# Expert products on unsplit float32 weights, with three sets of weight buffers

## The chip, the cores and the metric

The kernel runs on one core of a Trainium2 chip. Its time is the device time of one execution in microseconds. TensorE is written PE, VectorE DVE, ScalarE ACT, GpSimd POOL, and SyncE SP, the engine that issues most of the transfers.

## The reference

Two layers work on 512 latent and 256 context tokens of width 1024. Layer 0 runs a bidirectional state-space scan and a neighbourhood attention side by side, layer 1 a grouped-query attention. Each layer ends with the same kind of mixture of experts, and this is what the change touches:

```
xn2 = rmsnorm(h) * (1 + scale) + shift                  # 768 rows in layer 0, 512 in layer 1
router: sigmoid scores, one of 8 groups, two of its 4 experts for each row
for each of 32 experts:
    hid = silu(rows @ w_gate[e]) * (rows @ w_up[e])     # (n,1024) @ (1024,512), twice
    out = hid @ w_down[e]                               # (n,512) @ (512,1024)
h += gate * (weighted sum of each row's two outputs)
```

Everything is float32. Gate, up and down matrix of an expert have 2 MB each, so that a layer reads 32 x 6.29 MB of expert weights.

## The kernel before

The program is a row of stages with a barrier between any two, and in a stage each engine runs its own list of instructions with hand-written semaphore waits. A mixture of experts is five stages (`moe`, L1829): `norm_stage` (L234), `router_stage` (L1255), `experts_stage` (L1498), `more_blocks_stage` (L1691, which does nothing unless an expert has over 128 rows) and `combine_stage` (L1790).

**Norm.** SP issues the loads of gains and shifts, then those of expert 0's weights (`first_expert`, L1832), and behind them, as each tile of 128 rows is ready, its store to DRAM. DVE writes a tile with two instructions (L325, L329) into one of two buffers, and waits for the store of the tile two before (L324). PE transposes the tile, ACT copies it to `xT` for the router.

**Experts.** One block of at most 128 rows for each expert. POOL gathers the expert's rows from DRAM with an indirect transfer (L1488) into one buffer `xb` and scatters the results (L1494) from one buffer `yo`; its list has the scatter of e, then the gather of e+3. Gate and up weights are not multiplied as they are: ACT copies each half matrix, rounded, to `_hi` (L1609), DVE takes the remainder to `_lo` (L1657), and PE forms three products of the parts, high x high, high x low and low x high (`split_products`, L1465, records at L1472). The rows are split in the same way (L1614, L1662). The down matrix is multiplied unsplit, in float32 (L1599). PE's order in iteration e is: gate of e+1, transposes of the hidden values of e (L1585), up of e+1, transposes of the rows of e+2 (L1561), down of e. The row index of a matrix is cut as `(k p)`: partition p holds rows p, 128+p, ..., so that a partition's runs in DRAM are 2 KB long (gate, up) or 4 KB (down).

**Buffers.** There is one raw buffer for gate and one for up, each with a split copy, and two for down. SP loads half a matrix at a time, 1 MB, in the order gate, up, down; the load of a gate or up half waits until DVE has split the half before it, that of a down half until PE has used it (L1523 to L1529). All waits stand in SP's one list.

Of the kernel before, what the change touches and what calls it, by code (L numbers as in the profile page):

```python
# [233 lines left out]
def norm_stage(k, src, tiles, g_row, mod, xT, scratch, rows_out=None, out=None, prefetch=None,  # L234
               split=None):
# [27 lines left out]
    with k.stage() as block:  # L263
# [34 lines left out]
        def _(dve):  # L298
# [19 lines left out]
            for i, t in enumerate(tiles):  # L318
                cond = (0 if t < LT else 1) if mod else 0
                if i >= 2:  # L320
                    if turning:
                        dve.wait_ge(turned, i - 1)
                    if dst is not None:
                        dve.wait_ge(stored[i % 2], 16 * (i // 2))  # L324
                last = dve.scalar_tensor_tensor(out=xn[:, i % 2, :], in0=src(t), scalar=stat[:, 2, i:i + 1],  # L325
                                                in1=gains[:, cond, :], op0=ALU.mult, op1=ALU.mult)
                if mod:
                    link(last)
                    last = dve.tensor_tensor(xn[:, i % 2, :], xn[:, i % 2, :], shifts[:, cond, :], ALU.add)  # L329
# [925 lines left out]
def router_stage(k, T, r):  # L1255
# [153 lines left out]
def moe_views(k):  # L1409
# [4 lines left out]
    raw = k.overlay("expert_raw", k.results_at, 3 * W)  # L1414
    parts = k.overlay("expert_parts", k.big_at, 4 * W, F32R)
    second = k.overlay("expert_down", k.big_at + 4 * W, W)
    rows = k.overlay("expert_rows", k.big_at + 6 * W, 2 * D)
# [4 lines left out]
    for i, (nm, kk) in enumerate((("wg", KD), ("wu", KD), ("wd", DE // P))):  # L1422
        r[nm] = tiles(raw, i * W, kk, W // kk)
        if nm != "wd":
            r[nm + "_hi"], r[nm + "_lo"] = [tiles(parts, (2 * i + j) * W, kk, W // kk) for j in range(2)]
    r["down"] = [r["wd"], tiles(second, 0, DE // P, 2 * DE)]
    r["xb"], r["yo"] = rows[:, 0:D], rows[:, D:2 * D]
    r["hid"] = k.negb[:, 0:DE]
# [5 lines left out]
    turned = k.overlay("expert_rows_T", k.misc_at + 32 + 2 * NE, 4 * D, F32R)  # L1434
    r["xT"] = [[tiles(turned, (2 * s + j) * D, KD, P) for j in range(2)] for s in range(2)]
    hidden = k.overlay("expert_hidden_T", k.big_at + 6 * W + 2 * D, DE)
    r["hT"] = tiles(hidden, 0, DE // P, P)
# [3 lines left out]

    r["w_in"] = {n: [k.nc.alloc_semaphore(f"{n}{p}_in_{k.n_sems}") for p in range(2)] for n in KINDS[:2]}
    r["down_in"] = [[k.nc.alloc_semaphore(f"down{s}{p}_in_{k.n_sems}") for p in range(2)] for s in range(2)]
# [4 lines left out]
KINDS = ("wg", "wu", "wd")  # L1448


def load_piece(k, layer, r, eng, n, p, e):

    src = k.io[{"wg": "moe_w_gate", "wu": "moe_w_up", "wd": "moe_w_down"}[n]]
    w = (src[layer, bass.ds(e, 1)] if not isinstance(e, int) else src[layer, e:e + 1])
    half = r[n].shape[1] // 2
    dst = r["down"][e % 2] if n == "wd" else r[n]
    landed = r["down_in"][e % 2][p] if n == "wd" else r["w_in"][n][p]
    eng.dma_start(dst[:, p * half:(p + 1) * half, :],
                  w.rearrange("a (k p) n -> p (a k) n", p=P)[:, p * half:(p + 1) * half, :]).then_inc(landed, 16)
# [38 lines left out]
def experts_stage(k, layer, T, r):  # L1498
# [4 lines left out]
    hi_ok = {n: k.sem(f"{n}_high") for n in KINDS[:2]}  # L1503
    lo_ok = {n: k.sem(f"{n}_low") for n in KINDS[:2]}
    used = {n: k.sem(f"{n}_prod") for n in KINDS}
    x_in, y_out, cleared = k.sem("rows_in"), k.sem("pair_rows_out"), k.sem("rows_cleared")
    x_turned, xhi_ok, xT_ok, silu_ok, hid_ok = (k.sem("rows_T"), k.sem("rows_T_high"), k.sem("rows_T_low"),
                                                k.sem("gate_silu"), k.sem("hidden"))
    h_turned, hT_ok, y_ok = k.sem("hidden_T"), k.sem("hidden_T_copied"), k.sem("y_copied")

    def piece(ap, p):
        half = ap.shape[1] // 2
        return ap[:, p * half:(p + 1) * half]

# [3 lines left out]
    with k.stage() as block:  # L1518
        k.stage_sems += [s for n in KINDS[:2] for s in r["w_in"][n]] + r["down_in"][0] + r["down_in"][1]

        @block.sync
        def _(sp):
            def load(n, e):  # L1523
                for p in range(2):
                    if n != "wd":
                        sp.wait_ge(lo_ok[n], 2 * e - 1 + p)
                    elif e >= 2:
                        sp.wait_ge(used[n], 2 * e - 3 + p)
                    load_piece(k, layer, r, sp, n, p, e)  # L1529

            load("wg", 1)
            load("wu", 1)
            load("wd", 1)
            for e in range(NE):
                if e + 2 < NE:
                    load("wg", e + 2)
                    load("wu", e + 2)
                    load("wd", e + 2)

        @block.gpsimd  # L1540
        def _(pool):
            pool.memset(r["xb"], 0.0).then_inc(cleared, 1)
            pool.wait_ge(cleared, 1)
            for e in range(NE + 2):
                if e < NE:
                    if e >= 1:
                        pool.wait_ge(x_turned, e)
                    gather_rows(k, pool, r["xb"], r["idxs"][:, e, :]).then_inc(x_in, 16)
                if e >= 2:
                    pool.wait_ge(y_ok, e - 1)  # L1550
                    scatter_rows(k, pool, T, r["yo"], r["idxs"][:, e - 2, :]).then_inc(y_out, 16)
            pool.wait_ge(y_out, 16 * NE)

        @block.tensor
        def _(pe):
            def turn_rows(e):
                pe.wait_ge(x_in, 16 * e + 16)
                if e >= 1:
                    pe.wait_ge(xT_ok, e)
                for kk in range(KD):  # L1560
                    tr = pe.transpose(k.ps[:, 4 + kk // 4, (kk % 4) * P:(kk % 4 + 1) * P],  # L1561
                                      r["xb"][:, kk * P:(kk + 1) * P], k.ident)
                tr.then_inc(x_turned, 1)

            def gate_up(n, e):
                for p in range(2):
# [11 lines left out]
            for e in range(NE):  # L1578
# [5 lines left out]
                for kk in range(DE // P):  # L1584
                    tr = pe.transpose(k.ps[:, 6, kk * P:(kk + 1) * P], r["hid"][:, kk * P:(kk + 1) * P], k.ident)  # L1585
# [8 lines left out]
                for p in range(2):  # L1594
                    pe.wait_ge(r["down_in"][e % 2][p], 16 * (e // 2 + 1))
                    for half in range(2):
                        c = slice(half * 512, (half + 1) * 512)
                        for kk in range(p * DE // P // 2, (p + 1) * DE // P // 2):
                            mm = pe.matmul(k.ps[:, 2 + half, :], r["hT"][:, kk, :], r["down"][e % 2][:, kk, c],  # L1599
                                           start=(kk == 0), stop=(kk == DE // P - 1))  # L1600
                    mm.then_inc(used["wd"], 1)

        @block.scalar
        def _(act):
            def high(n, p, e):
                act.wait_ge(r["w_in"][n][p], 16 * (e + 1))
                if e >= 1:
                    act.wait_ge(used[n], 2 * e - 1 + p)
                act.activation(piece(r[n + "_hi"], p), piece(r[n], p), ACT.Copy).then_inc(hi_ok[n], 1)  # L1609

            def high_rows_T(e):

                act.wait_ge(x_turned, e + 1)
                act.activation(r["xT"][e % 2][0], x_ps, ACT.Copy).then_inc(xhi_ok, 1)  # L1614

            def copy_y(e):
                act.wait_ge(used["wd"], 2 * e + 2)
                if e >= 1:
                    act.wait_ge(y_out, 16 * e)
                act.activation(r["yo"], k.ps[:, 2:4, :].rearrange("p a n -> p (a n)"), ACT.Copy).then_inc(y_ok, 1)  # L1620

            def silu(e):
                act.wait_ge(used["wg"], 2 * e + 2)
                if e >= 1:
                    act.wait_ge(h_turned, e)
                act.activation(r["hid"], k.ps[:, 0, :], ACT.Silu).then_inc(silu_ok, 1)

            high("wg", 0, 0)
            high_rows_T(0)
            for n, p, e in (("wg", 1, 0), ("wu", 0, 0), ("wu", 1, 0)):  # L1630
                high(n, p, e)
            high_rows_T(1)
            high("wg", 0, 1)
            silu(0)
            for n, p in (("wg", 1), ("wu", 0), ("wu", 1)):
                high(n, p, 1)
            for e in range(NE):
                if e >= 1:
                    copy_y(e - 1)
                if e + 2 < NE:  # L1640
# [480 lines left out]
```

## Time and profile before

| | us |
|---|---|
| runs (3) | 3686.86, 3703.32, 3704.09; median 3703.32 |
| the profiled execution | 3696.23, its span 3694.4 |
| PE busy in the span | 3045.5 |
| DVE busy | 1706.9 |
| ACT busy | 1334.2 |

The page gives busy time by engine, the span in 40 slices, and groups of instructions. A row of the timeline has the start in us, the duration in us, the engine, the line, the operation, its output and inputs, how many are merged in the row (x), and in brackets the idle time before it and what ended it. PE runs its matrix products in a pipeline, so a row's duration holds the last one's tail; the distance between starts is what one costs. PEclk or "PEclk" in the tables is the granted clock of PE as a share of 2.4 GHz: 0.50 is its lower level of 1.2 GHz.

### The profile page before, as it was taken

The numbers are of one execution on the slowest core, as the hardware profiler recorded it, in microseconds if no ns is written. First come the engines' busy times: TensorE is split into PE (matmuls) and PEld (weight loads), VectorE is DVE, ScalarE is ACT, GpSimd is POOL, SyncE is SP. The second block draws the span as 40 slices with busy tenths as digits, with TensorE's granted clock in tenths as the row PEclk, the third lists the DMA queues.
The fourth block names the chain that finished last, engine by engine and source line by source line (L and its number), as shares of the span: only waits on it lengthen the run. The fifth ranks groups of instructions, "written<-read, shape, count | busy, mean of one in ns | idle before, by whom it ended". The sixth has DMA issues, their size and how long they took to land. (4 is left out here: it accounts for less than half of the span.)

```text
span 3694.4 us, 30418 instructions
## 1 busy us (share of the span) xinstructions
PE 3045.5 (82%) x11814; PEld 2044.6 (55%) x11822; DVE 1706.9 (46%) x2036; ACT 1334.2 (36%) x1697; POOL 242.8 (7%) x184
## 2 busy tenths in 40 slices
PE   7788996689978887649999999385998469999993
PEld 2277673578844444546666666173445446666662
DVE  6742636232145454325555545336554345455553
ACT  5521331211133333105545445222442145454542
POOL 0000002100000000011111111000000011111110
PEclk9988758899987777859999999685999589999997
DMA  8910001022110101318888898310001368888893
GB/s 312 329 48 6 1 1 46 17 80 64 40 37 17 19 15 39 126 37 312 310 325 319 312 327 318 145 46 13 1 1 40 123 239 315 324 317 317 315 326 133
DMA packets 295695, 564.31 MB, mean 153 GB/s; under 512 B 64867, under 2 KB 79563, under 8 KB 295499
## 3 DMA queue, kind: packets, MB, share of 16 engines
q1 hardware_dynamic: 276479, 541.31, 41.4%
q0 software_dynamic: 19072, 21.05, 1.6%
q8 instruction: 95, 1.56, 0.2%
q14 instruction: 49, 0.40, 0.0%
HBM read 566.99 MB, written 41.44 MB: 165 GB/s over the span
## 5 line engine op out<-in xcount | busy, mean ns | idle before, releaser
L1657 DVE TENSOR_TENSOR expert_parts<-expert_raw,expert_parts 128x2048 fp32r<-128x2048 f32 x256 | 585.5, 2289 | 634.0 <-ACT expert_parts L1609 633.5
L1472 PE MATMUL ps<-expert_parts,expert_rows_T 128*128 128x512 f32 x3072 | 758.7, 403 | 62.5 <-issue 56.4
L1609 ACT ACTIVATE expert_parts<-expert_raw 128x2048 fp32r<-128x2048 f32 x256 | 488.2, 1910 | 646.4 <-DMA expert_raw<-in_moe_w_gate_dram 509.9
L1472 PEld LDWEIGHTS ps<-expert_parts,expert_rows_T 128*128 128x128 f32 x3072 | 573.5, 190 | 239.8 <-issue 101.4
L1599 PE MATMUL ps<-expert_down,expert_hidden_T 128*128 128x512 f32 x512 | 225.4, 593 | 2.5 <-ACT expert_rows L1620 2.4
L1599 PE MATMUL ps<-expert_raw,expert_hidden_T 128*128 128x512 f32 x512 | 225.0, 592 | 0.0
L1128 PE MATMUL ps<-xt,work 128*128 128x512 f32 x384 | 215.6, 721 | 1.8 <-ACT xt L1170 1.8
L347 PE MATMUL ps<-const,work 128*128 128x128 f32 x224 | 53.6, 420 | 185.0 <-DVE work L329 158.4
L1116 PE MATMUL ps<-const,misc 128*128 128x128 f32 x832 | 144.7, 315 | 59.9 <-ACT xt L1170 59.3
L1494 POOL DMA_INDIRECT pairs<-expert_rows,misc x64 | 118.8, 1856 | 1119.8 <-ACT expert_rows L1620 1119.8
L1116 PEld LDWEIGHTS ps<-const,misc 128*128 128x128 f32 x832 | 111.8, 163 | 123.0 <-issue 104.7
L1106 PE MATMUL ps<-work 64*128 64x512 f32 x256 | 165.6, 731 | 12.7 <-ACT misc L1151 10.3
L1599 PEld LDWEIGHTS ps<-expert_down,expert_hidden_T 128*128 128x128 f32 x512 | 94.8, 190 | 110.5 <-issue 107.6
L1599 PEld LDWEIGHTS ps<-expert_raw,expert_hidden_T 128*128 128x128 f32 x512 | 94.9, 190 | 107.3 <-issue 107.1
L1128 PEld LDWEIGHTS ps<-xt,work 128*128 128x128 f32 x384 | 86.9, 235 | 119.5 <-issue 112.3
L347 PEld LDWEIGHTS ps<-const,work 128*128 128x128 f32 x224 | 43.1, 220 | 196.2 <-DVE work L329 167.8
L1472 PE MATMUL ps<-mod_parts,cond_parts 128*2 128x512 f32 x576 | 136.9, 401 | 17.3 <-DVE mod_parts L482 17.3
L1196 DVE TENSOR_REDUCE misc<-ps 128x1 f32<-128x768 f32 (+1 forms) x96 | 74.6, 777 | 144.4 <-PE ps L1107 144.0
L1170 ACT ACTIVATE xt<-ps 128x768 f32<-128x768 f32 x128 | 102.8, 804 | 83.0 <-PE ps L1116 82.2
L1472 PE MATMUL ps<-x_high,naqkv_parts 128*128 128x256 f32 (+1 forms) x512 | 125.4, 337 | 4.1 <-DVE naqkv_parts L482 4.1
L1561 PE MATMUL ps<-const,expert_rows 128*128 128x128 f32 x512 | 69.1, 279 | 69.7 <-DMA expert_rows<-rows,misc 69.3
L482 DVE TENSOR_TENSOR mod_parts<-mod_raw,mod_parts 128x2048 fp32r<-128x2048 f32 x48 | 109.8, 2292 | 27.8 <-DMA results<-in_b_mod_dram 14.3
(296 smaller groups left out, 4378.6 us busy)
## 6 DMA issues: line engine op xcount, KB each, us to landing
expert_raw<-in_moe_w_gate_dram SPq DMA_DIRECT2D x128, 1024.0 KB, 9.6
expert_raw<-in_moe_w_up_dram SPq DMA_DIRECT2D x128, 1024.0 KB, 14.1
expert_raw<-in_moe_w_down_dram SPq DMA_DIRECT2D x64, 1024.0 KB, 4.8
expert_down<-in_moe_w_down_dram SPq DMA_DIRECT2D x64, 1024.0 KB, 4.8
mod_raw<-in_w_mod_dram SPq DMA_DIRECT2D x48, 1024.0 KB, 5.8
naqkv_raw<-in_ab_w_in_dram SPq DMA_DIRECT2D x24, 512.0 KB, 3.5
work<-pairs SPq DMA_DIRECT2D x20, 512.0 KB, 9.1
work<-mods SPq DMA_DIRECT2D x16, 512.0 KB, 7.0
```

Source lines behind the costliest of these rows:

```text
L347: tr = pe.transpose(k.ps[:, 2 * (i % 2) + kk // 4, (kk % 4) * P:(kk % 4 + 1) * P], xn[:, i % 2, kk * P:(kk + 1) * P], k.ident)
L482: dve.tensor_tensor(slot(low_ring, c), slot(raw_ring, c), slot(high_ring, c).bitcast(F32), ALU.subtract).then_inc(lo_ok, 1)
L1106: pe.matmul(k.ps[:, 2 * (n % 2), :], qT(h, u), kT(h, 0, N_LAT), start=True, stop=True)
L1116: tr = pe.transpose(k.ps[:, 4 + kt // 4, (kt % 4) * P:(kt % 4 + 1) * P], prob_of(n)[:, kt * P:(kt + 1) * P], k.ident)
L1128: mm = pe.matmul(k.ps[:, 6 + i % 2, 0:src.shape[1]], vv(h, kt + (LT if is_ctx else 0)), src, start=(kt == 0), stop=(kt == keys - 1))
L1170: act.activation(dst, src, ACT.Copy).then_inc(pt_ok, 1)
L1196: dve.tensor_reduce(s[:, 1:2], scores_ps(n), AX.X, ALU.max, negate=True).then_inc(mx_done, 1)
L1472: mm = pe.matmul(out, stat[a], move[b], start=(first and i == 0), stop=(last and i == 2))
L1494: return pool.indirect_dma_start(out=k.pairs, out_offset=bass.IndirectOffsetOnAxis(ap=idx[:, 1:2], axis=0), in_=src, in_offset=None, bound ...
L1599: mm = pe.matmul(k.ps[:, 2 + half, :], r["hT"][:, kk, :], r["down"][e % 2][:, kk, c], start=(kk == 0), stop=(kk == DE // P - 1))
L1609: act.activation(piece(r[n + "_hi"], p), piece(r[n], p), ACT.Copy).then_inc(hi_ok[n], 1)
L1657: dve.tensor_tensor(piece(r[n + "_lo"], p), piece(r[n], p), piece(r[n + "_hi"], p).bitcast(F32), ALU.subtract).then_inc(lo_ok[n], 1)
```

## The change

Gate and up weights are multiplied as they arrive, unsplit, in float32, as down was. The copies and subtractions that made the parts are gone, for the rows too, which ACT copies once. The space gives three full sets of weight buffers (`slots`); a load of matrix n of expert e waits until PE has used that of expert e-3. A load is a whole matrix, 2 MB, cut as `(p k)`: partition p takes rows 8p to 8p+7 (down: 4p to 4p+3), a run of 16 KB. To match, the rows of the normalised stream are written permuted (L325, L329 with strided operands) and so are the SwiGLU values, and the router's weights are cut the same way. `xb`, `yo` and `hid` have two buffers each. The prefetch in the norm stage takes the weights of experts 0 and 1. POOL's order stays (scatter of e, then gather of e+3), and DVE now copies the transposed hidden values.

```diff
@@ norm_stage, DVE
+                if interleaved:
+                    last = dve.scalar_tensor_tensor(out=xn[:, i % 2, :].rearrange("p (k q) -> p q k", k=KD),
+                                                    in0=src(t).rearrange("p (q k) -> p q k", k=KD),
+                                                    scalar=stat[:, 2, i:i + 1],
+                                                    in1=gains[:, cond, :].rearrange("p (q k) -> p q k", k=KD),
+                                                    op0=ALU.mult, op1=ALU.mult)
...
+                    if interleaved:
+                        x3 = xn[:, i % 2, :].rearrange("p (k q) -> p k q", k=KD)
+                        last = dve.tensor_tensor(x3, x3, shifts[:, cond, :].rearrange("p (q k) -> p k q", k=KD), ALU.add)
@@ router_stage, SP
-            sp.dma_start(rw, io["router_w"].rearrange("(k p) e -> p k e", p=P)).then_inc(rw_in, 16)
+            sp.dma_start(rw, io["router_w"].rearrange("(p k) e -> p k e", p=P)).then_inc(rw_in, 16)
@@ moe_views
+    homes = (("expert_a", k.results_at), ("expert_b", k.work_at + 9312), ("expert_c", k.big_at))
...
+def load_weight(k, layer, r, eng, n, e):
+    src = k.io[{"wg": "moe_w_gate", "wu": "moe_w_up", "wd": "moe_w_down"}[n]]
+    eng.dma_start(r["slots"][e % SLOTS][n], src[layer, e:e + 1].rearrange("a (p k) n -> p (a k) n", p=P))\
+        .then_inc(r["w_in"][e % SLOTS][n], 16)
@@ experts_stage
+                if e >= SLOTS:
+                    sp.wait_ge(used[n], e - SLOTS + 1)
+                load_weight(k, layer, r, sp, n, e)
+
+            for e in range(2, NE):
+                load("wg", e)
+                load("wu", e)
+                load("wd", e)
+
+        @block.gpsimd
+        def _(pool):
+            def gather(e):
+                if e >= 2:
+                    pool.wait_ge(x_turned, e - 1)
+                gather_rows(k, pool, r["xbs"][e % 2], r["idxs"][:, e, :]).then_inc(x_in[e % 2], 16)
+
+            for xb in r["xbs"]:
+                pool.memset(xb, 0.0).then_inc(cleared, 1)
+            pool.wait_ge(cleared, 2)
+            gather(0)
+            gather(1)
             for e in range(NE):
                 if e + 2 < NE:
+                    gather(e + 2)
+                pool.wait_ge(y_ok, e + 1)
+                scatter_rows(k, pool, T, r["yos"][e % 2], r["idxs"][:, e, :]).then_inc(y_out[e % 2], 16)
+            for s in range(2):
+                pool.wait_ge(y_out[s], 16 * (NE // 2))
...
+            def weights_in(n, e):
+                pe.wait_ge(r["w_in"][e % SLOTS][n], 16 * (e // SLOTS + 1))
+
             def gate_up(n, e):
-                for p in range(2):
-                    pe.wait_ge(lo_ok[n], 2 * e + 1 + p)
-                    for kk in range(p * KD // 2, (p + 1) * KD // 2):
-                        mm = split_products(pe, k.ps[:, 0 if n == "wg" else 1, :], [x[:, kk, :] for x in r["xT"][e % 2]],
-                                            (r[n + "_hi"][:, kk, :], r[n + "_lo"][:, kk, :]), kk == 0, kk == KD - 1)
-                    mm.then_inc(used[n], 1)
+                weights_in(n, e)
+                for kk in range(KD):
+                    mm = pe.matmul(k.ps[:, 0 if n == "wg" else 1, :], r["xT"][e % 2][:, kk, :],
+                                   r["slots"][e % SLOTS][n][:, kk, :], start=(kk == 0), stop=(kk == KD - 1))
+                mm.then_inc(used[n], 1)
@@ experts_stage, ACT
+            def copy_rows_T(e):
+                act.wait_ge(x_turned, e + 1)
+                act.activation(r["xT"][e % 2], x_ps, ACT.Copy).then_inc(xT_ok, 1)
+
+            def silu(e):
+                act.wait_ge(used["wg"], e + 1)
+                if e >= 2:
+                    act.wait_ge(h_turned, e - 1)
+                act.activation(r["hids"][e % 2].rearrange("p (k q) -> p q k", k=DE // P),
+                               k.ps[:, 0, :].rearrange("p (q k) -> p q k", k=DE // P), ACT.Silu).then_inc(silu_ok, 1)
...
+            for e in range(NE):
+                if e + 1 < NE:
+                    silu(e + 1)
+                if e + 2 < NE:
+                    copy_rows_T(e + 2)
+                copy_y(e)
@@ experts_stage, DVE
+            for e in range(NE):
                 dve.wait_ge(silu_ok, e + 1)
+                dve.wait_ge(used["wu"], e + 1)
+                hid = r["hids"][e % 2].rearrange("p (k q) -> p k q", k=DE // P)
+                dve.tensor_tensor(hid, hid, k.ps[:, 1, :].rearrange("p (q k) -> p k q", k=DE // P), ALU.mult)\
+                    .then_inc(hid_ok, 1)
+                dve.wait_ge(h_turned, e + 1)
+                dve.tensor_copy(r["hT"], h_ps).then_inc(hT_ok, 1)
@@ moe
+    def first_experts(sp):
+        for e in range(2):
+            for n in KINDS:
+                load_weight(k, layer, r, sp, n, e)
```

## Rows read from the trace of the kernel before

**Rows 1.** The page's first two parts: busy us by engine; GB/s in 40 slices.

```profile
PE 3045.5 (82%) x11814; PEld 2044.6 (55%) x11822; DVE 1706.9 (46%) x2036; ACT 1334.2 (36%) x1697; POOL 242.8 (7%) x184
...
GB/s 312 329 48 6 1 1 46 17 80 64 40 37 17 19 15 39 126 37 312 310 325 319 312 327 318 145 46 13 1 1 40 123 239 315 324 317 317 315 326 133
```

**Rows 2.** Table by stretch, both expert stages: length, busy us, PEclk, DMA share, GB/s.

```profile
1700.00:2290.00 590.00, 558.48 (x2141) 374.73 (x2142) 304.54 (x169) 292.24 (x225) 84.58 (x57) 0.99 0.88 319
3020.00:3600.00 580.00, 553.91 (x2150) 372.77 (x2149) 302.55 (x168) 291.46 (x224) 81.48 (x57) 1.00 0.89 320
```

**Rows 3.** Timeline of one expert's period in layer 0, PE, SP, ACT and POOL.

```profile
1911.17 5.85 PE L1472 MATMUL ps<-expert_parts,expert_rows_T 128*128 128x512 f32 x24
1911.28 1.03 ACT L1620 ACTIVATE expert_rows<-ps 128x1024 f32<-128x1024 f32 x1 [1.56 <-PE ps L1599]
1911.69 1.02 SPq L1458 DMA_DIRECT2D expert_raw<-in_moe_w_gate_dram  x2
1913.11 1.05 POOL L1494 DMA_INDIRECT pairs<-expert_rows,misc  x1 [17.19 <-ACT expert_rows L1620]
1914.46 1.02 POOL L1488 DMA_INDIRECT expert_rows<-rows,misc  x1 [0.31 <-issue]
1916.86 0.60 PE L1585 MATMUL ps<-const,negb 128*128 128x128 f32 x4
1917.21 5.86 PE L1472 MATMUL ps<-expert_parts,expert_rows_T 128*128 128x512 f32 x24
1922.90 1.04 PE L1561 MATMUL ps<-const,expert_rows 128*128 128x128 f32 x8
1923.78 7.03 PE L1599 MATMUL ps<-expert_down,expert_hidden_T 128*128 128x512 f32 x16
```

**Rows 4.** Groups of instructions by line: count, busy us, mean ns, idle before.

```profile
L1472 PE MATMUL ps<-expert_parts,expert_rows_T 128*128 128x512 f32 x3072 | 758.7, 403 | 62.5 <-issue 56.4 <-DVE expert_rows_T L1662 4.7 <-DVE expert_parts L1657 1.1
L1599 PE MATMUL ps<-expert_raw,expert_hidden_T 128*128 128x512 f32 x512 | 225.0, 592 | 0.0
```

**Rows 5.** Timeline, first gate and last down product of each expert stage.

```profile
1665.46 7.40 PE L1472 MATMUL ps<-expert_parts,expert_rows_T 128*128 128x512 f32 x24 [2.37 <-DVE expert_rows_T L1662]
...
2329.23 7.10 PE L1599 MATMUL ps<-expert_down,expert_hidden_T 128*128 128x512 f32 x16 [1.21 <-ACT expert_rows L1620]
...
2982.83 7.48 PE L1472 MATMUL ps<-expert_parts,expert_rows_T 128*128 128x512 f32 x24 [2.37 <-DVE expert_rows_T L1662]
...
3634.41 7.11 PE L1599 MATMUL ps<-expert_down,expert_hidden_T 128*128 128x512 f32 x16 [1.21 <-ACT expert_rows L1620]
```

**Rows 6.** Waits, us in total, times, longest: ACT (1800 to 2200), SP (span).

```profile
ACT expert_parts L1609 <- DMA expert_raw<-in_moe_w_gate_dram: 168.8, 39, 9.2
...
SPq L1458 <- PE ps L1599: 907.6, 120, 15.3
```

**Rows 7.** Timeline of layer 0's norm stage: DVE's idle time before the third tile.

```profile
1565.49 1.28 DVE L325 SCALAR_TENSOR_TENSOR work<-stream,misc,work 128x1024 f32<-128x1024 f32 x1 [9.49 <-DMA rows<-work]
1566.81 1.22 DVE L329 TENSOR_TENSOR work<-work 128x1024 f32<-128x1024 f32 x1
```

**Rows 8.** Table by stretch, as in rows 2, while the norm stage's loads run.

```profile
1541.00:1562.00 21.00, 3.94 (x16) 3.14 (x16) 7.39 (x7) 7.55 (x12) 0.00 (x0) 0.50 1.01 388
```

**Rows 9.** Router timeline: DVE on 192 elements, contiguous, then steps of four.

```profile
1606.80 0.36 DVE L1377 TENSOR_TENSOR work<-work 128x192 f32<-128x192 f32 x1
1607.20 0.49 DVE L1379 TENSOR_REDUCE work<-work 128x24 f32<-128x192 f32 x1
```

**Rows 10.** The gathers (L1488): us from issue to landing, least, median and most.

```profile
DMA to landing us min/median/max: 3.2/8.0/9.7
```

**Rows 11.** Timeline: layer 0's first gather, and the transposes that it released.

```profile
1653.01 2.67 POOL L1488 DMA_INDIRECT expert_rows<-rows,misc  x1 [0.85 <-POOL expert_rows L1542]
1654.79 13.87 SPq L1458 DMA_DIRECT2D expert_raw<-in_moe_w_gate_dram  x2
...
1661.12 1.97 PE L1561 MATMUL ps<-const,expert_rows 128*128 128x128 f32 x8 [34.87 <-DMA expert_rows<-rows,misc]
```

More of the change, by code:

```diff
@@ L234, in norm_stage @@
 def norm_stage(k, src, tiles, g_row, mod, xT, scratch, rows_out=None, out=None, prefetch=None,
-               split=None):
+               split=None, interleaved=False):
     nc = k.nc
@@ L1413, in moe_views @@
     W = KD * DE
[L1414 to L1417, printed above, removed]
     def tiles(ap, at, kk, n):
         return ap[:, at:at + kk * n].rearrange("p (k n) -> p k n", k=kk)
[L1422 to L1428, printed above, removed]
+    homes = (("expert_a", k.results_at), ("expert_b", k.work_at + 9312), ("expert_c", k.big_at))
+    r["slots"] = []
+    for nm, at in homes:
+        raw = k.overlay(nm, at, 3 * W)
+        r["slots"].append({n: tiles(raw, i * W, KD if n != "wd" else DE // P, DE if n != "wd" else 2 * DE)
+                           for i, n in enumerate(KINDS)})
+    for n in KINDS:
+        r[n] = r["slots"][0][n]
+    out = k.overlay("expert_out", k.work_at + 6144, 2 * D + 2 * DE)
+    r["yos"] = [out[:, s * D:(s + 1) * D] for s in range(2)]
+    r["hids"] = [out[:, 2 * D + s * DE:2 * D + (s + 1) * DE] for s in range(2)]
     m = k.misc
@@ L1448 @@
 KINDS = ("wg", "wu", "wd")
-def load_piece(k, layer, r, eng, n, p, e):
+SLOTS = 3
+def load_weight(k, layer, r, eng, n, e):
     src = k.io[{"wg": "moe_w_gate", "wu": "moe_w_up", "wd": "moe_w_down"}[n]]
[L1454 to L1459, printed above, removed]
+    eng.dma_start(r["slots"][e % SLOTS][n], src[layer, e:e + 1].rearrange("a (p k) n -> p (a k) n", p=P))\
+        .then_inc(r["w_in"][e % SLOTS][n], 16)
 THREE = ((0, 0), (0, 1), (1, 0))
@@ L1518, in experts_stage @@
     with k.stage() as block:
-        k.stage_sems += [s for n in KINDS[:2] for s in r["w_in"][n]] + r["down_in"][0] + r["down_in"][1]
+        k.stage_sems += [s for slot in r["w_in"] for s in slot.values()]
         @block.sync
@@ L1593, in _ @@
                 pe.wait_ge(hT_ok, e + 1)
[L1594 to L1601, printed above, removed]
+                weights_in("wd", e)
@@ L1603, in _ @@
+                for half in range(2):
+                    c = slice(half * 512, (half + 1) * 512)
+                    for kk in range(DE // P):
+                        mm = pe.matmul(k.ps[:, 2 + half, :], r["hT"][:, kk, :], r["slots"][e % SLOTS]["wd"][:, kk, c],
+                                       start=(kk == 0), stop=(kk == DE // P - 1))
+                mm.then_inc(used["wd"], 1)
         @block.scalar
         def _(act):
[L1605 to L1609, printed above, removed]
@@ L1830, in moe @@
     r = moe_views(k)
-    def first_expert(sp):
-        for n in KINDS:
-            for p in range(2):
-                load_piece(k, layer, r, sp, n, p, 0)
+    def first_experts(sp):
+        for e in range(2):
+            for n in KINDS:
+                load_weight(k, layer, r, sp, n, e)
     norm_stage(k, lambda t: k.h[:, t, :], range(T), k.io["norm2_g"][layer:layer + 1, :], (layer, 4, 3), k.xT,
-               k.rw[:, 0:8 * D], rows_out=k.rows, prefetch=first_expert)
+               k.rw[:, 0:8 * D], rows_out=k.rows, prefetch=first_experts, interleaved=True)
     router_stage(k, T, r)
```

136 lines of the change are left out of this document (29 added, 107 removed).

## The prediction

> **What bounds the kernel now.** I read the slices of the page first, then a table by stretch, then one expert's timeline, then the waits. The slices [rows 1] show two long plateaus in which 310 to 326 GB/s are moved: they are the two expert stages, and the change lies in them. In both, PE is busy 558.5 of 590 us and 553.9 of 580 us (95%), at full clock, while DVE and ACT are busy about half the time and the DMA engines 0.88 to 0.89 [rows 2]. So two resources are near their ends together. The timeline [rows 3] says what one expert asks of PE, by distances between starts: gate 1916.86 - 1911.17 = 5.69 us for 24 records, transposes of the hidden values 0.35, up 5.69, transposes of the rows 1922.90 to 1923.78 = 0.88. Down is 16 records; the last one ends 0.59 after its start [rows 4], so they are (7.03 - 0.59)/15 = 0.43 us apart and cost 6.87. Sum 19.48 us.
>
> From the first gate product to the end of the last down product layer 0 takes 2336.3 - 1665.5 = 670.9 us, layer 1 3641.5 - 2982.8 = 658.7 [rows 5]. PE's own work is 32 x 19.48 = 623.4. The other 47 and 35 us are PE waiting. ACT waits for gate weights (168.8 us in 400 us, [rows 6]), DVE for ACT, PE for DVE; and SP's loads stand behind a wait for the down products (907.6 us in total), so the loads are late also because each kind has one buffer. The reader should see that PE is 93 to 95% used: removing every wait is worth at most 82 us, and anything added to PE counts at once.
>
> **The change, part by part.**
>
> *Products.* Gate and up go from 24 split records of 0.237 us to unsplit ones. How many and how long is seen in down, which has the same form already: 512 products of down in both layers leave 2 x 512 records (the row in [rows 4] is one of two equal groups), so an unsplit product is two records of 0.43 us, 0.86 in all, against 3 x 0.237 = 0.71 for the three split ones. Eight of them are 6.87 us instead of 5.69. An expert then needs 3 x 6.87 + 0.35 + 0.88 = 21.84 us of PE, 2.36 more. I take that as certain within 0.1: same shapes, types and clock.
>
> *Loads.* 6.29 MB for each expert. With three sets of buffers only the rate counts. While the norm stage's loads run, 388 GB/s are moved [rows 8], 16.2 us for an expert; at the stages' own 319 GB/s it would be 19.7. Both are under 21.84. So the waits of 47 and 35 us go and PE is late next, always. Stage: 32 x 21.84 = 698.9, less the first rows' transposes, which lie ahead of the first gate (0.9), plus the first gate at the lower clock (7.40 against 5.85 us, [rows 3, 5]: 1.6), plus the wait for the last hidden values (1.2, rows 5) and the last record's tail (0.2): 701. That is +30.1 in layer 0 and +42.3 in layer 1, +72.4.
>
> *Splitting.* DVE's and ACT's copies and subtractions go. Neither engine sets the pace after the change, since a load is multiplied as it lands; what they give is in the waits above and not counted again. DVE's copy of the hidden values and the strided SwiGLU operands lie under 6.9 us of up or down products; uncovered they would cost some 0.7 us an expert.
>
> *Prefetch in the norm stage.* SP's list has the weight loads ahead of the stores of the normalised rows. Today DVE sits 9.49 us before the third tile until the first store has landed behind 6.29 MB of weights [rows 7]. Twice the bytes at 388 GB/s keep it 16.2 us longer. It is exposed: nothing else runs then. In the layers' sum +32.4. Bounds: 0 if the long runs doubled the rate, for which no row speaks; +39.4 at 319 GB/s. I take 32, the rate of the same place.
>
> *Strided operands in the norm stage.* No row has them on 1024 elements. In the router 192 elements take 0.36 us contiguous and 0.49 in a reduction with steps of four elements [rows 9]. These small rows carry some 0.15 us of fixed cost, so 0.34 against 0.21, 1.6 times. On 1.28 and 1.22 us [rows 7] less that fixed cost this is +0.65 each, 1.3 a tile. The first two tiles are under the wait for the stores; four tiles of layer 0 and two of layer 1 are not: +7.8. Bounds 0 and +15 (twice the duration).
> The Trainium skill (SBUF — State Buffer, under "Door 1: The DMA port swizzle") says that a line of SBUF is 16 bytes and that each access crossing to a new line pays a penalty. By it the steps of 8 and 128 elements cost no less than the step of 4 in the row; read as a rate halved it would be the upper bound, 7 us above my sum.
>
> *First gather.* Rows of expert 0 must arrive before anything else in the stage. It was issued at 1653.01 and released PE at 1661.12 [rows 11]. Now 6.29 MB for expert 2 are issued ahead of it at once, and a second buffer is cleared before it; DVE's subtraction behind it goes (1.2 us). I take +2.3 a layer, +4.6; bounds -2 and +20 (each gather behind the whole load of 16 us, less what it waited before).
>
> *Router weights* in longer runs: some tenths of a us in either direction, taken as 0.
>
> Sum: 72.4 + 32.4 + 7.8 + 4.6 = 117.2. On the profiled execution's own 3696.2 us this is 3813. The median of the three runs stands 7 above that execution, one run 9 below; I say 3815.
>
> **Rivals.**
>
> *A, the gathers become late (4130 us).* The cover of a gather is the thin one. It is issued 3.2 us after the down products of an expert end (1914.46 against 1911.28, where ACT's copy of their result starts, [rows 3]) and must be in when the up products of the next but one have ended: 6.87 + 0.35 + 6.87 = 14.1 us after the same point, 10.9 us later. It takes 8.0 us in the median, 9.7 at most, but 3.2 at least [rows 10], so about 5 us are the load traffic beside it, in runs of 2 and 4 KB. The change makes a run 16 KB, and SP's three loads of the next set are all released by the end of the same down products: 16.2 us of traffic with the scatter and the gather in its middle. If each row of a gather has to let a long run pass, the gather lands when the burst is over, 18 to 19 us after down instead of 14.1. PE then waits 4 to 5 us for some 60 experts, 240 to 300 us, and a first gate after idle time costs 1.6 more (rows 3, 5), up to 90 more. 3813 + 315 is about 4130; from 3880 (1.2 us late) to 4200. It decides from a landing of 10.9 us. For it: 5 of 8 us are already traffic, and the first gather took 8.1 us beside a single 1 MB load [rows 11], against the 3.2 of rows 10. Against: if the sharing goes by bytes, nothing changes.
> The Trainium skill (DMA: Bandwidth & Descriptors, "Queues, rings and completion order") says that a DMA engine takes turns between queues by whole packets of several descriptors, and a descriptor is one contiguous run. By that rule the estimate is this rival's time; no row here separates turns by run from turns by bytes.
>
> *B, loads slower than PE (4025 us).* Long runs could be read worse than short ones. From under 6.29 MB / 21.84 us = 288 GB/s they decide; at 250 GB/s an expert takes 25.2 us, +3.3 x 64 = +212. The rows of 319 and 388 GB/s speak against it.
>
> *C, faster (3460 us).* If an unsplit record of gate and up took 0.237 us, as a split one does, PE would need 16 x 0.237 = 3.8 for each, 15.7 an expert, and the loads at 16.2 would bound: 32 x 16.2 + 5 = 523, so -148 - 136 + 45 = -239. It decides from a record under 0.37 us, where PE's 2.4 more turn into less than the waits and the norm stage's 45 us. Down's 0.43 with the same shapes speaks against it.
>
> *D, the run is cut into small pieces after all.* Then the loads behave as in the rows of before, gathers stay at 8 us, and the time is that of the forecast: 3815 to 3830.
>
> **How the numbers follow.** Forecast (PE bound, gathers covered) with D: 0.49, its own range 3785 to 3850 (bounds of the norm stage's terms). A: 0.37. B: 0.06. C: 0.05. Something unseen: 0.03. The range must reach into A: 3780 to 4200, which leaves out C, the far end of A and the unseen, some 0.15. A difference of 0.5% (about 18 us) is what a measurement of this kernel can tell from none. Slower: forecast, A, B and a third of the unseen, 0.93. Within 0.5%: the rest of the unseen, 0.02. Faster: C, 0.05.
>
> **What would show it.** Gate, up and down each 6.87 us in the new timeline, 0.43 between records; PE busy 99% of the expert stages and 699 to 703 us a stage: forecast. PE idle before the row transposes with a DMA as releaser and gathers landing over 10.9 us: A. PE idle before gate or up on weights: B. DVE's idle time before the third tile near 25 us and its tiles at 3.8 instead of 2.5 us: the norm terms. The forecast is wrong if PE has over 3% idle time in the expert stages, or if an unsplit product there is not 0.86 us.

## The result, and the profile after

The changed kernel takes 4163 us (median of 4 runs, 4151 to 4167) against 3699 (4 runs, 3687 to 3704): 1.126 times as long, 95% interval 1.122 to 1.129. The forecast was 3815; the time lies in the range, but where rival A had put it (4130).

The page of the kernel after, its first parts: busy us by engine; GB/s in 40 slices; DMA packets by size.

```profile
PE 3315.5 (80%) x10798; PEld 1923.6 (46%) x10798; DVE 1118.1 (27%) x1780; ACT 866.9 (21%) x1377; POOL 187.3 (4%) x186
...
GB/s 317 251 42 5 1 12 45 72 66 45 18 18 18 9 96 124 193 245 226 226 246 243 222 242 114 137 11 1 1 36 170 220 231 230 244 244 233 230 238 98
DMA packets 151552, 564.10 MB, mean 135 GB/s; under 512 B 59748, under 2 KB 74700, under 8 KB 126796
```

The two plateaus of [rows 1] have sunk from 310 to 326 GB/s to 220 to 246. 151552 - 126796 = 24756 packets have 8 KB or more, and 64 experts x 3 matrices x 128 partitions are 24576 runs: about one such packet for each run, so the loads are not cut into small pieces.

The table by stretch of the kernel after, both expert stages: length, busy us of PE, PEld, DVE, ACT and POOL, PEclk, DMA share, GB/s.

```profile
1700.00:2290.00 590.00, 507.07 (x1269) 239.84 (x1268) 28.96 (x42) 65.17 (x63) 40.56 (x40) 0.92 0.58 231
3260.00:3850.00 590.00, 514.21 (x1303) 245.75 (x1302) 29.66 (x43) 67.23 (x65) 42.49 (x42) 0.94 0.58 234
```

Read it against [rows 2]. DVE and ACT have nearly nothing to do now, the DMA engines are idle 42% of the time instead of 12%, and PE is busy 86 to 87% instead of 95%. On the average of the stage no engine and no transfer rate is full: something is late. Within one expert's period the loads come as a burst: from 2106 to 2112 us the DMA share is 0.78, from 2112 to 2120 it is 1.03 at 433 GB/s, and from 2098.5 to 2106 nothing is moved. The waits name it (engine, line, released by what: us in total, times, longest).

```profile
PEld ps L1564 <- DMA expert_rows<-rows,misc: 343.5, 58, 39.1
PE ps L1564 <- DMA expert_rows<-rows,misc: 296.9, 58, 39.0
```

Two of the 58 are each layer's first gather, which PE always awaited (38.97 and 34.63 us; before 34.87 and 29.85, part of the norm stage's term); the other 56 come to 223.3 us, 4.0 each. The row says what is late, the timeline why. One period of the kernel after, PE, SP and POOL:

```profile
2096.68 1.97 PE L1564 MATMUL ps<-const,expert_rows 128*128 128x128 f32 x8 [3.62 <-DMA expert_rows<-rows,misc]
2098.44 7.76 PE L1603 MATMUL ps<-expert_b,expert_hidden_T 128*128 128x512 f32 x16
2106.04 7.03 PE L1574 MATMUL ps<-expert_a,expert_rows_T 128*128 128x512 f32 x16
2106.23 0.33 SPq L1468 DMA_DIRECT2D expert_b<-in_moe_w_down_dram  x1
2106.61 0.43 SPq L1468 DMA_DIRECT2D expert_c<-in_moe_w_gate_dram  x1
2107.08 0.43 SPq L1468 DMA_DIRECT2D expert_c<-in_moe_w_up_dram  x1
2108.06 1.02 POOL L1504 DMA_INDIRECT pairs<-expert_out,misc  x1 [24.98 <-ACT expert_out L1624]
2109.38 1.01 POOL L1498 DMA_INDIRECT expert_rows<-rows,misc  x1 [0.31 <-issue]
2112.91 0.60 PE L1590 MATMUL ps<-const,expert_out 128*128 128x128 f32 x4
2113.34 7.03 PE L1574 MATMUL ps<-expert_a,expert_rows_T 128*128 128x512 f32 x16
2124.63 1.97 PE L1564 MATMUL ps<-const,expert_rows 128*128 128x128 f32 x8 [4.26 <-DMA expert_rows<-rows,misc]
```

The reader should follow it from 2106.04. The down products are over; within 1.5 us SP issues 6.29 MB of loads, 2 us later POOL issues the scatter, and 3.3 us later the gather. Gate and up are done 14.2 us after down; the gather's rows aren't there, and PE stands 4.26 us. Then eight transposes take 1.97 us instead of 1.04 [rows 3], and down 9.14 to its last end instead of 7.03 (7.76 after the gap of 3.62 us in the first row). The table by stretch gives the granted clock: 1.00 from 2112 to 2120 us, where PE works without a gap, and 0.50 from 2124.6 to 2129, behind the idle time. PE has come out of it at the lower of its clocks. The landings, from the view of the DMA issues (us from issue to landing, median): the gather, which was at 8.0 before, then the scatter, which was at 8.3.

```profile
expert_rows<-rows,misc POOLq DMA_INDIRECT x64, 14.7
pairs<-expert_out,misc POOLq DMA_INDIRECT x64, 10.3
```

First gate and last down product of each stage, timeline of the kernel after, as [rows 5]:

```profile
1695.17 9.78 PE L1574 MATMUL ps<-expert_a,expert_rows_T 128*128 128x512 f32 x16 [1.11 <-ACT expert_rows_T L1611]
...
2575.63 7.11 PE L1603 MATMUL ps<-expert_b,expert_hidden_T 128*128 128x512 f32 x16 [0.83 <-ACT expert_out L1624]
...
3250.96 10.13 PE L1574 MATMUL ps<-expert_a,expert_rows_T 128*128 128x512 f32 x16 [1.11 <-ACT expert_rows_T L1611]
...
4105.49 7.11 PE L1603 MATMUL ps<-expert_b,expert_hidden_T 128*128 128x512 f32 x16 [0.83 <-ACT expert_out L1624]
```

The stages last 887.6 and 861.6 us, where they lasted 670.9 and 658.7: +419.6. The norm stages in layer 0, DVE's third tile, as [rows 7]:

```profile
1587.10 1.96 DVE L326 SCALAR_TENSOR_TENSOR work<-stream,misc,work 128x1024 f32<-128x1024 f32 x1 [20.26 <-DMA rows<-work]
1589.10 2.00 DVE L338 TENSOR_TENSOR work<-work 128x1024 f32<-128x1024 f32 x1
```

From the first instruction of the norm stage on the sums (L311) to the first gate product it is 138.8 and 114.6 us, before 117.0 and 93.5: +42.9 for both layers. Together 462.5 of the 470.9 us by which the spans differ (4165.3 - 3694.4). The other 8 us lie ahead of layer 0's norm stage, which in this execution began 7.9 us later; that moment moved between 1545 and 1557 us over the profiles of this study with no order by kernel, so nothing is made of it.

### The profile page after: what moved, and what is told of

Read it like the earlier page. It is cut to its first block and busy times, and to the rows that moved or that the text cites. A ratio compares the mean times of both kernels' runs of the same rounds, so it can differ in the third digit from the quotient of the medians.

```text
span 4165.3 us, 27354 instructions
## 1 busy us (share of the span) xinstructions
PE 3315.5 (80%) x10798; PEld 1923.6 (46%) x10798; DVE 1118.1 (27%) x1780; ACT 866.9 (21%) x1377; POOL 187.3 (4%) x186
## 2 busy tenths in 40 slices
DMA packets 151552, 564.10 MB, mean 135 GB/s; under 512 B 59748, under 2 KB 74700, under 8 KB 126796
## 5 line engine op out<-in xcount | busy, mean ns | idle before, releaser
L1574 PE MATMUL ps<-expert_a,expert_rows_T 128*128 128x512 f32 x704 | 315.2, 602 | 2.2 <-ACT expert_rows_T L1611 2.2
L1574 PE MATMUL ps<-expert_b,expert_rows_T 128*128 128x512 f32 x704 | 309.4, 593 | 0.0
L1574 PE MATMUL ps<-expert_c,expert_rows_T 128*128 128x512 f32 x640 | 281.3, 593 | 0.0
L1564 PEld LDWEIGHTS ps<-const,expert_rows 128*128 128x128 f32 x512 | 88.8, 201 | 346.6 <-DMA expert_rows<-rows,misc 343.5
L1574 PEld LDWEIGHTS ps<-expert_a,expert_rows_T 128*128 128x128 f32 x704 | 134.3, 194 | 163.2 <-issue 160.1
L1574 PEld LDWEIGHTS ps<-expert_b,expert_rows_T 128*128 128x128 f32 x704 | 132.4, 191 | 157.5 <-issue 157.5
L1574 PEld LDWEIGHTS ps<-expert_c,expert_rows_T 128*128 128x128 f32 x640 | 120.4, 191 | 143.2 <-issue 143.2
L1603 PE MATMUL ps<-expert_b,expert_hidden_T 128*128 128x512 f32 x352 | 179.5, 669 | 1.7 <-ACT expert_out L1624 1.7
L1117 PE MATMUL ps<-work 64*128 64x512 f32 x256 | 166.1, 733 | 12.6 <-ACT misc L1162 10.3
L1603 PE MATMUL ps<-expert_a,expert_hidden_T 128*128 128x512 f32 x352 | 173.2, 650 | 0.0
L1603 PE MATMUL ps<-expert_c,expert_hidden_T 128*128 128x512 f32 x320 | 163.7, 671 | 0.0
## 6 DMA issues: line engine op xcount, KB each, us to landing
expert_b<-in_moe_w_gate_dram SPq DMA_DIRECT2D x22, 2048.0 KB, 13.3
expert_c<-in_moe_w_gate_dram SPq DMA_DIRECT2D x20, 2048.0 KB, 13.3
```

Source lines behind the costliest of these rows:

```text
L1117: pe.matmul(k.ps[:, 2 * (n % 2), :], qT(h, u), kT(h, 0, N_LAT), start=True, stop=True)
L1574: mm = pe.matmul(k.ps[:, 0 if n == "wg" else 1, :], r["xT"][e % 2][:, kk, :], r["slots"][e % SLOTS][n][:, kk, :], start=(kk == 0), stop=(k ...
L1603: mm = pe.matmul(k.ps[:, 2 + half, :], r["hT"][:, kk, :], r["slots"][e % SLOTS]["wd"][:, kk, c], start=(kk == 0), stop=(kk == DE // P - 1))
```

## The experiments

Three theories stood after the result. **Late gathers by run length** (L in the expectations): a gather's rows wait behind 16 KB runs, so the landing grows with the run at equal bytes. **Late gathers by traffic** (B): the three loads released at once fill the queues whatever their runs. **Late gathers by order** (S): POOL issues the gather behind a scatter, which waits for ACT's copy of the down products.

**1. Short runs (e1).** The changed kernel with rows dealt out as before: runs of 2 and 4 KB, nothing permuted, three sets of buffers and unsplit products kept.

```diff
-    ...rearrange("a (p k) n -> p (a k) n", p=P))
+    ...rearrange("a (k p) n -> p (a k) n", p=P))
```
(and the strided views of the SwiGLU values, of the norm stage and of the router weights taken out)

> The changed kernel with every weight matrix cut as (k p) again: runs of 2 KB (gate, up) and 4 KB (down), still one 2 MB transfer per matrix, three sets of buffers and unsplit products; no permuted rows, so no strided operands in the norm stage. Theory L (each row of a gather or scatter lets one run of the loads pass, so the length of a run sets when a gather lands): gathers back to a median of 8 us, under the 10.9 that PE covers, PE 99% busy in the expert stages, 3800 to 3820 us. Rival B (what counts is the 6.29 MB released at once beside the gather, whatever its runs): gathers stay at 14 to 15 us, 4140 to 4160 us. Rival S (the late landing comes from POOL's and the scatter's place ahead of the gather, not from the loads): as B.

Measured: 3801.1 us, 1.028 of the kernel before (1.023 to 1.033). The table by stretch shows PE without a gap and more bytes moved than in the kernel after (305 GB/s against 231); below it the landings.

```profile
1750.00:2250.00 500.00, 500.00 (x1372) 235.90 (x1371) 31.74 (x46) 60.10 (x69) 44.71 (x44) 1.00 0.83 305
```

```profile
expert_rows<-rows,misc POOLq DMA_INDIRECT x64, 7.7
pairs<-expert_out,misc POOLq DMA_INDIRECT x64, 7.4
```

SP releases the same three loads at the same point after down, and the gathers land in 7.7 us. They land while the burst is still under way: in one period the loads are issued from 2096.30 on and the last of them, of 2097.27, takes 19 to 20 us to land (median), but the gather of 2099.45 some 8. In the kernel after, the gather lands at about the end of the burst: it is issued at 2109.38 and lands in 14.7, the last load is issued at 2107.08 and lands in 18 (medians again). Neither the traffic alone nor the order alone makes a gather late: without the long runs and the permutation 362 us are gone. And the transfers are still 2 MB each, so it isn't their size either.

**2. The gather a period earlier, runs of 16 KB kept (e2).**

```diff
-            for e in range(NE):
+            for e in range(NE + 1):
                 if e + 2 < NE:
                     gather(e + 2)
-                pool.wait_ge(y_ok, e + 1)
-                scatter_rows(... e ...)
+                if e >= 1:
+                    pool.wait_ge(y_ok, e)
+                    scatter_rows(... e - 1 ...)
```

> The changed kernel, runs of 16 KB kept; only POOL's list differs: each scatter stands one expert later, so that the gather of e+3 follows the scatter of e-1 and is issued when PE has transposed the rows before, about 15 us after a down product and ahead of the next. Theories L and B: the gather now has about 20 us and meets the end of the burst or none of it, so it is never waited for: PE bound, 3813 to 3830 us. If the loss had another cause than the gathers' landing (PE's clock or the loads), the time stays near 4163.

Measured: 3814.0 us, 1.031 (1.025 to 1.038). The gathers still take 15.0 us (median), but PE doesn't wait for one after the first of each layer (the two waits in the row are those).

```profile
PE ps L1565 <- DMA expert_rows<-rows,misc: 72.0, 2, 39.0
```

The timeline corrects one thing in the expectation: the gather isn't issued at an earlier moment of the period, still some 3.3 us after the end of down, but it is the gather for the expert after, so it has a whole period of 21.9 us more. First gate and last down of both stages, timeline of this kernel:

```profile
1695.82 9.91 PE L1575 MATMUL ps<-expert_a,expert_rows_T 128*128 128x512 f32 x16 [1.11 <-ACT expert_rows_T L1612]
...
2393.23 7.10 PE L1604 MATMUL ps<-expert_b,expert_hidden_T 128*128 128x512 f32 x16 [0.83 <-ACT expert_out L1625]
...
3065.17 9.61 PE L1575 MATMUL ps<-expert_a,expert_rows_T 128*128 128x512 f32 x16 [1.11 <-ACT expert_rows_T L1612]
...
3762.28 7.10 PE L1604 MATMUL ps<-expert_b,expert_hidden_T 128*128 128x512 f32 x16 [0.83 <-ACT expert_out L1625]
```

704.5 and 704.2 us. The stages of the kernel after are 183.1 and 157.4 us longer: 340.5 us are the price of late gathers, the lower clock after each included, and the whole difference of the two spans is 343.2.

**3 and 4. The same permutation in 4 and 2 transfers a matrix (e3, e4)**: runs of 4 KB and of 8 KB.

```diff
+    h = dst.shape[1] // 4          # e4: // 2
+    for j in range(4):
+        eng.dma_start(dst[:, j * h:(j + 1) * h, :], w[:, j * h:(j + 1) * h, :])...
```
(and PE waits until all four, or both, parts of a matrix are there)

> The changed kernel with each matrix loaded by four transfers of 512 KB, each with a run of 4 KB per partition; layout, permutation, buffers, bytes released at once and POOL's list as in the changed kernel. Theory L: gathers at 8 to 9.5 us, 3813 to 3850 us. Rivals B and S: gathers at 14 to 15 us, about 4150 us.

> As the kernel with runs of 4 KB, but two transfers of 1 MB per matrix with runs of 8 KB. Theory L: a landing between those of 4 and 16 KB, about 10.5 to 11.5 us, at the edge of what PE covers: 3820 to 3920 us. Rivals B and S: about 4150 us.

Measured: 3806.9 us, 1.030 (1.027 to 1.033), 6 us under what had been expected, and 3826.9 us, 1.035 (1.031 to 1.039), as expected. The gathers' rows in the view of DMA issues, of the one and of the other:

```profile
expert_rows<-rows,misc POOLq DMA_INDIRECT x64, 8.8
pairs<-expert_out,misc POOLq DMA_INDIRECT x64, 8.0
```

```profile
expert_rows<-rows,misc POOLq DMA_INDIRECT x64, 10.5
pairs<-expert_out,misc POOLq DMA_INDIRECT x64, 8.6
```

The bytes are the same, and for 4, 8 and 16 KB the placing of rows too: with the run at 2 and 4 (e1), 4, 8 and 16 KB the gathers land in 7.7, 8.8, 10.5 and 14.7 us. The moment of issue is not quite the same. In the kernel after, SP has issued everything 1.5 us after down, with the gather at 3.3. The six issues of e4 take until 3.4 us after down, just when the gather goes out. The twelve of e3 take until 6.4, and their last four stand behind the gather. So of the steps down from 16 KB, the one to 8 KB is the cleanest. At 8 KB some gathers go past the cover of 10.9 us (the longest took 12.0): PE waits for gathers 76.0 us, 19 times, and when the two first ones of the layers, 36.5 and 31.1 us, are set aside, 8.4 us in 17 short waits are left.

```profile
PE ps L1567 <- DMA expert_rows<-rows,misc: 76.0, 19, 36.5
```

The run length is shown as a cause of the long landing; that the bound of 10.9 us decides is shown by PE, full at 8.8 and with short gaps at 10.5. How the DMA engines take turns is not seen in any of these rows.

**5. Prefetch of one expert only (f1)**, on top of e1.

```diff
-        for e in range(2):
-            for n in KINDS:
-                load_weight(k, layer, r, sp, n, e)
+        for n in KINDS:
+            load_weight(k, layer, r, sp, n, 0)
```
(and SP's loads in the expert stage start at expert 1)

> The kernel with short runs (e1), but the norm stage prefetches expert 0 alone, as before the change; expert 1's weights are loaded first thing in the expert stage. Theory N (the second expert's prefetch is paid in the norm stage, behind whose loads the stores of the rows stand): DVE's wait before the third tile back from 24.2 to about 9.5 us, 14.7 us gained in each layer, and expert 1 arrives in time: 3801 - 29 = 3770 to 3775 us. Rival (what the norm stage gives back is lost at the start of the expert stage, where PE waits for expert 1): about 3800 us.

Measured: 3778.5 us, 1.021 (1.017 to 1.024), 22.6 under e1 and 3.5 above the upper end of what had been expected. DVE's third tile of layer 0 in e1 and then in f1:

```profile
1586.45 1.28 DVE L332 SCALAR_TENSOR_TENSOR work<-stream,misc,work 128x1024 f32<-128x1024 f32 x1 [24.20 <-DMA rows<-work]
```

```profile
1573.78 1.29 DVE L332 SCALAR_TENSOR_TENSOR work<-stream,misc,work 128x1024 f32<-128x1024 f32 x1 [8.93 <-DMA rows<-work]
```

From L311 to the first gate product e1 has 130.2 and 107.5 us, f1 114.6 and 92.7: 15.6 and 14.8 a layer, 30.4 in all, near the forecast's 32.4. The stages are as long in f1 as in e1 (704.5 against 703.7 in layer 0), so the second expert's weights aren't needed so early. The medians differ by 22.6 only, but e1's two runs are 12.7 us apart.

**6. The gather ahead of the scatter, both after down (f2)**, 16 KB runs kept.

```diff
+            gather(2)
             for e in range(NE):
-                if e + 2 < NE:
-                    gather(e + 2)
                 pool.wait_ge(y_ok, e + 1)
+                if e + 3 < NE:
+                    gather(e + 3)
                 scatter_rows(...)
```

> The changed kernel, runs of 16 KB and the same moment for both; only the gather of e+3 is issued ahead of the scatter of e instead of behind it, both after the down products of e. Theory L in full (scatter and gather share one queue, and every row of both lets a long run pass, so a gather pays for the scatter's rows too): the gather lands after 9 to 11 us, with 12.2 us covered, and the scatter takes the long time: 3813 to 3840 us. Rival G (only the gather's own rows count): the gather still lands after 14 to 15 us, PE idles about 2.5 us an expert and starts cold: 4000 to 4080 us.

Measured: 3816.8 us, 1.031 (1.028 to 1.035). The landings have changed places with those of the kernel after:

```profile
expert_rows<-rows,misc POOLq DMA_INDIRECT x64, 10.4
pairs<-expert_out,misc POOLq DMA_INDIRECT x64, 14.7
```

The gather is issued at 2102.04, 2.0 us after the end of down (2100.05 in this timeline), lands in 10.4 and isn't late. It is issued 1.3 us sooner after down than in the kernel after, but that alone would not do: with 14.7 us to its landing it would still come 16.7 us after down, 2.5 too late. Which of the two stands first in POOL's list decides 347 us. So the late gather has two parts that need each other: 16 KB runs beside the indirect transfers, and the scatter ahead of it, which is slowed by the runs too (8.3 to 10.3 us). Either taken away is enough. The price of standing second grows with the run: in e1 the gather lands 0.3 us later than the scatter ahead of it, in e3 0.8, in e4 1.9, in the kernel after 4.4.

**7 and 8. What the kernel before was waiting for (f3, f4).** The forecast gave the change credit for PE's waits of 47 and 35 us. Whether they came from the DMA rate or from late issues wasn't tested by it. f3 is the kernel before, only SP's order changed: the down halves, for which a buffer comes free last, are issued after the gate and up loads of the expert after.

```diff
-            load("wd", 1)
-            for e in range(NE):
-                if e + 2 < NE:
-                    load("wg", e + 2)
-                    load("wu", e + 2)
-                    load("wd", e + 2)
+            for e in range(1, NE):
+                if e + 1 < NE:
+                    load("wg", e + 1)
+                    load("wu", e + 1)
+                load("wd", e)
```

f4 adds to it a gather ahead of the scatter in POOL's list (the scatter one place later).

> The kernel before the change, split products kept; SP's list alone is changed: the down halves of an expert are issued after the gate and up halves of the next, so that these no longer stand behind a wait for down products. Theory W (47 and 35 us of PE's waits in the expert stages come from loads issued late): 30 to 60 us gained, 3640 to 3670 us. Rival R (the 319 GB/s are what the DMA engines give here): no change, 3695 to 3700 us; and if the gathers land later because more bytes move beside them, up to 3710.

> As the one before, and POOL's list has the gather of e+3 ahead of the scatter of e, issued when PE has transposed the rows of e+2, 7 us before the down products of e end. Theory W: the thin cover of the gathers is gone, PE within 1 to 3% of full use in the expert stages, 3625 to 3660 us. Rival R: no change against the kernel before.

Measured: f3 3638.9 us, 0.983 (0.980 to 0.985); f4 3623.5 us, 0.979 (0.976 to 0.982). Both lie 1 to 2 us under what had been expected, and both beat the kernel before and the kernel after. Table by stretch of f3, then of f4:

```profile
1750.00:2250.00 500.00, 491.21 (x1916) 332.88 (x1915) 272.32 (x151) 265.57 (x201) 51.70 (x51) 1.00 0.96 337
```

```profile
1750.00:2250.00 500.00, 500.00 (x1961) 342.01 (x1960) 281.12 (x156) 272.82 (x207) 53.63 (x51) 1.00 0.98 345
```

In [rows 2] the DMA engines had a share of 0.88 at 319 GB/s; in f4 it is 0.98 at 345 GB/s, and PE has no gap. First gate and last down product of both stages, timeline of f4:

```profile
1673.50 7.59 PE L1472 MATMUL ps<-expert_parts,expert_rows_T 128*128 128x512 f32 x24 [2.37 <-DVE expert_rows_T L1661]
...
2290.34 7.11 PE L1598 MATMUL ps<-expert_down,expert_hidden_T 128*128 128x512 f32 x16 [1.21 <-ACT expert_rows L1619]
...
2944.50 8.57 PE L1472 MATMUL ps<-expert_parts,expert_rows_T 128*128 128x512 f32 x24 [2.37 <-DVE expert_rows_T L1661]
...
3562.33 7.10 PE L1598 MATMUL ps<-expert_down,expert_hidden_T 128*128 128x512 f32 x16 [1.21 <-ACT expert_rows L1619]
```

They last 624.0 and 624.9 us where PE's own work is 623.4. f3's last 636.6 and 628.3 us by the same two points. So 64.7 of the 80.7 us came from SP's new order: those waits were loads issued late, behind a wait in SP's list for the down buffer. The other 16.0 came with the gather ahead of the scatter; in f3 PE still waits for gathers 17 times. All of it could be had for a new order of a few lines, with the cheaper split products and one raw buffer for gate and one for up kept.

## Why the prediction was wrong

Its steps in their order:

- **PE is the bound, and removing every wait is worth at most 82 us.** Right: f4 takes 46.9 and 33.8 us off the stages, 80.7. But the loads were not late for want of buffers, as the prediction has it ("because each kind has one buffer"): f4 keeps the buffers of the kernel before and PE has no gap.
- **Products, 6.87 us a matrix.** Right: 16 records of 592 ns, 6.87 us between starts. The transposes of the hidden values cost 0.43 instead of 0.35 (2106.92 to 2107.36 in f2's timeline, 2112.91 to 2113.34 above). An expert needs 21.92 us, not 21.84.
- **Stage 701 us if the gathers are covered.** e2 measured 704.4. The 0.08 of the transposes over 32 experts is 2.6, a colder first gate (9.9 us against 7.03 warm, where 1.6 had been set) 1.3, a shorter last wait gives 0.4 back.
- **"PE bound, gathers covered". This is the step that failed**, at 340.5 us. The working had the numbers that were needed: issue 3.2 us after down, cover of 10.9 us, the load burst with the gather in its middle, a landing 18 to 19 us after down (measured 3.3 + 14.7 = 18.0), a wait of 4 to 5 us (measured 4.0). It was then left as a rival at 0.37, since no row could tell turns by run from turns by bytes. But they leaned one way: 5 of 8 us were traffic already, and the slack was 1.2 us above the longest landing. The case "nothing changes" had to hold almost exactly while the run grew from 4 to 16 KB, so the rows gave it no claim to be the likelier one. The rule of the Trainium skill (DMA: Bandwidth & Descriptors, "Queues, rings and completion order"), that a DMA engine takes turns between queues by whole packets of descriptors, spoke for the rival too. The series of 7.7, 8.8, 10.5 and 14.7 us agrees with it in direction: at equal bytes the landing grows with the run.
- **Rival A's price** was 4130. The waits were foreseen at 240 to 300 us (measured 223.3), the lower clock after them at up to 90 (the rest of the 340.5, 340.5 - 223.3 = 117, or 2.1 us for each of 56 waits, where 1.6 had been set), so 340.5 where 315 had been. The second part was priced by the first gate product only, but what follows the wait are transposes and down products, and these groups hold it (line, shape, count, busy us, mean ns, idle before), of the kernel after:

```profile
L1564 PE MATMUL ps<-const,expert_rows 128*128 128x128 f32 x512 | 112.1, 392 | 296.9 <-DMA expert_rows<-rows,misc 296.9
...
L1603 PE MATMUL ps<-expert_b,expert_hidden_T 128*128 128x512 f32 x352 | 179.5, 669 | 1.7 <-ACT expert_out L1624 1.7
```

In e2 the transposes are busy 68.2 us in the same view, 43.9 less, and the three groups of down products, of which one stands here, 450.1 instead of 516.4, 66.3 less: 110 of the 117.

- **Its mechanism lacked one part**: the scatter. The working named it among the traffic; f2 shows that without its place ahead of the gather PE would have waited for none but the first of each layer.
- **Prefetch, +32.4.** 26.8 by the moment of the third tile (from L311 30.7 and 30.4 us, before 17.0 and 17.3), 30.4 by taking it away in e1 against f1. Within its bounds.
- **Strided operands, +1.3 a tile.** 1.96 and 2.00 us against 1.28 and 1.22 [rows 7]: +1.46. Right, and short of a halved rate: the duration grew 1.5 to 1.6 times. **First gather, +2.3 a layer.** From POOL's clearing to the first gate product 16.8 and 16.5 us against 14.3 and 13.9: +2.6. From the third tile on the two terms had 12.4 us together and took 8.1 + 8.0 = 16.1; in layer 1 some 2.5 us between the last tile and POOL's clearing were not followed further. All of the norm stage: 44.8 foreseen, 42.9 measured.
- **Loads fast enough (against B).** Right: e1 moves 305 GB/s with PE full. **D** is out by the packet counts, **C** by the 592 ns a record.

With the gathers covered the forecast's 3813 is what e2 (3814), f2 (3817), e3 (3807) and e1 (3801, without the strided operands) measured. The sum was sound; its condition wasn't. That e2 agrees to 1 us is in part luck: its two stages came out 7 us longer than foreseen and its norm stages 5 us shorter, and its two runs are 20 us apart.

## What to carry to other kernels

A transfer made faster or larger is to be priced also by what it does to the small, latency-bound transfers beside it. Take the cover of each such transfer (from issue to the instruction that needs it), set its longest landing against it, and if the slack is as thin as here (1.2 us under a cover of 10.9), treat "it becomes late" as the forecast until a row says otherwise. That limit is advice drawn from this one case. A gather that has its index early should stand ahead of, or a period away from, the scatter that waits for a result; here either was worth some 350 us. And before paying for a new bound to remove waits (2.36 us of PE an expert here), try whether a new order of issues removes them: here it gave 2.1% with no new cost.

## What the runs showed of the hardware

- The median landing of an indirect gather of up to 128 rows of 4 KB beside 6.29 MB of loads, a scatter ahead of it: 7.7 us with runs of 2 and 4 KB, 8.8 with 4 KB, 10.5 with 8 KB, 14.7 with 16 KB; with the scatter behind it instead of ahead of it 10.4 at 16 KB. At 16 KB the second of the two indirect transfers took 4.3 to 4.4 us more than the first, whichever it was; with runs of 2 and 4 KB it took 0.3 more.
- The long runs alone did not slow the loads: a 2 MB gate load landed in 13.0 to 13.3 us (medians of the three buffers), and in e1, with runs of 2 KB, in 14.4 to 15.3. With the gathers in time, from 1750 to 2250 us, e2 moved 304 GB/s at a DMA share of 0.75 and e1 305 at 0.83.
- Elementwise float32 work of DVE on 128x1024 with one side in steps: 1.96 and 2.00 us instead of 1.28 and 1.22.
- Idle gaps of 3.6 and 4.3 us before the row transposes were followed by eight of them in 1.97 us instead of 1.04, and by down products in 7.76 and 9.14 us instead of 7.03; over 56 such gaps the time lost beyond the gap itself was 2.1 us each, by the difference to e2, and the granted clock of the stretch was 0.92 instead of 0.99.
